# Own-row projections as products of high and low parts in a streaming encoder step on 8 cores

### What does this kernel compute?

```python
def mixing_block(h, a_conv_prev, a_s, b_conv_prev, b_h, c_s, w_in, ...):
    proj = h @ w_in
    splits = np.cumsum(IN_SIZES)[:-1].tolist()
    a_qkv, a_z, a_b, a_a, b_x, b_gate, c_q, c_f, c_i, c_g = jnp.split(proj, splits, axis=-1)
    qkv, a_conv_new = causal_dwconv(a_qkv, a_conv_prev, a_conv_w)
    q, k, v = [t.reshape(bsz, length, H_A, -1) for t in jnp.split(jax.nn.silu(qkv), 3, axis=-1)]
    ...
    o_a, a_s_new = gated_delta_rule(q, k, v.astype(f32), g, beta, a_s.astype(f32))
    o_a = rmsnorm(o_a, a_norm) * jax.nn.silu(a_z.astype(f32).reshape(bsz, length, H_A, DV_A))
    ...
    y_b = (hb * jax.nn.gelu(b_gate.astype(f32))).astype(dt)
    q_c = jax.nn.silu(c_q.astype(f32)).reshape(bsz, length, H_C, DK_C)
    ...
    o_c = rmsnorm(o_c, c_norm) * jax.nn.silu(c_g.astype(f32).reshape(bsz, length, H_C, DV_C))
    out = jnp.concatenate([o_a, y_b, o_c], axis=-1) @ w_out
```

### Which lines change?

The four own-row kinds join the kinds whose slots are split (in two pieces of 512 columns each, one for each step of q, bg_cq and z), and each of their fp32 steps becomes three fp32r matmuls. `XO` holds a high and a low copy of the own rows instead of their sum. The residual rows `x_pk` take the room that `XO` leaves behind, and so are loaded only after all own-row products are done. The scheduler's cost of a step of these kinds is changed, and `Parts` keeps its slices counting steps rather than list entries.

```diff
@@ -85,6 +85,7 @@
 
 
 NARROW = ("gates", "k", "v", "b_x", "c_f", "c_i")
+OWN_ROWS = ("q", "bg_cq", "z", "c_g")
 OUTS = [("gates", 0)] + [("b_x", i) for i in range(2)] + [("k", i) for i in range(4)] + [("v", i) for i in range(4)]
 OUTS += [(kind, i) for kind in ("c_f", "c_i") for i in range(2)] + [("q", 0), ("bg_cq", 0), ("z", 0), ("c_g", 0)]
 OUTS += [("w_k", 0), ("w_k", 1), ("w_v", 0), ("w_v", 1)]
@@ -116,7 +117,7 @@
 
 def splits(n):
 
-    return OUTS[SLOTS[n][0]][0] in NARROW + ("w_k", "w_v")
+    return OUTS[SLOTS[n][0]][0] in NARROW + OWN_ROWS + ("w_k", "w_v")
 
 
 
@@ -244,7 +245,7 @@
 
 MO_ORDER = (2, 0, 3, 1)
 
-STEP_COST = {"w_k": 1.4, "w_v": 1.4, "c_g": 0.43, "c_i": 0.7}
+STEP_COST = {"w_k": 1.4, "w_v": 1.4, "c_g": 0.35, "c_i": 0.7, "q": 0.7, "bg_cq": 0.7, "z": 0.7}
 
 
 def schedule():
@@ -263,7 +264,7 @@
                 low = []
             for m in [m for m in SPLIT if SPLIT_AFTER.get(m) == n]:
 
-                if OUTS[SLOTS[m][0]][0] in ("w_k", "w_v"):
+                if OUTS[SLOTS[m][0]][0] in OWN_ROWS + ("w_k", "w_v"):
                     low += [(x, m, piece, 2) for piece in range(2) for x in ("w", "low")]
                 else:
                     got += [("w", m, 0, 1), ("low", m, 0, 1)]
@@ -320,8 +321,20 @@
 
     q, bg, z, cg, wk = parts("q"), parts("bg_cq"), parts("z"), parts("c_g"), parts("w_k", 0)
     g, take = G_OF[("q", 0)], [[("take", G_OF[(kind, 0)])] for kind in ("bg_cq", "z", "c_g")]
-    q = q[:1] + [("hg_prep", 5)] + q[1:2] + [("hg_prep", 6)] + q[2:3] + [("hg_prep", 7)] + q[3:4] + [("hg_prep", 8)] + q[4:]
-    fill += q[:4] + [("mem", 0), ("mem", 1), ("mem_split", 0)] + q[4:8] + [("mem", 2), ("mem", 3), ("mem_split", 1)] + q[8:10] + [("mem", 4), ("mem", 5), ("mem_split", 2)] + q[10:]
+    class Parts(list):
+
+
+        def __getitem__(self, at):
+            no, got = -1, []
+            for x in self:
+                no += x[0] == "part"
+                if (at.start or 0) <= max(no, 0) < (at.stop or len(self)):
+                    got.append(x)
+            return got
+
+    q, bg, z, cg = (Parts(x) for x in (q, bg, z, cg))
+    q = Parts(q[:1] + [("hg_prep", 5)] + q[1:2] + [("hg_prep", 6)] + q[2:3] + [("hg_prep", 7)] + q[3:4] + [("hg_prep", 8)] + q[4:])
+    fill += q[:2] + [("mem", 0), ("mem", 1), ("mem_split", 0)] + q[2:4] + [("mem", 2), ("mem", 3), ("mem_split", 1)] + q[4:6] + [("mem", 4), ("mem", 5), ("mem_split", 2)] + q[6:]
     fill += turned("q")[0] + [("mem", 6), ("mem", 7), ("mem_split", 3)] + bg[:2] + [("turn", g)] + bg[2:4] + [("tap", g, 0)] + bg[4:5] + [("tap", g, 1)] + bg[5:6]
     fill += [("tap", g, 2)] + bg[6:7] + [("tap", g, 3)] + bg[7:] + turned("bg_cq")[0]
     fill += z[:2] + turned("bg_cq")[1][:1] + take[0] + z[2:3] + [("post", g)] + turned("bg_cq")[1][1:] + z[3:5] + [("l2sq", 4), ("rg_y",)] + z[5:]
@@ -410,7 +423,6 @@
             return ctx.enter_context(nc.semaphore(name))
 
 
-        x_pk = sb("x_pk", [P, 2, PACK])
         raw = sb("raw", [P, RAW, KC * P])
 
         ident = sb("ident", [P, P])
@@ -436,7 +448,12 @@
         tails = sb("tails", [P, 32])
 
 
-        XO = sb("XO", [P, KC, N])
+
+        own_ctx = ExitStack()
+        XO = sb("XO", [P, 2, KC, N], F32R, into=own_ctx)
+        own_ctx.close()
+        x_pk = sb("x_pk", [P, 2, PACK])
+        sb("x_pk_room", [P, 2 * KC * N - 2 * PACK])
         Kn = sb("Kn", [P, 2, D])
         Vn = sb("Vn", [P, 2, D])
         mstat = sb("mstat", [P, 16])
@@ -578,9 +595,7 @@
 
         def operand(kind, kk):
 
-            if kind in LATE:
-                return {"w_out": mixT, "w_o": qT, "down": F}.get(kind, xw)[:, kk, :]
-            return XO[:, kk, :]
+            return {"w_out": mixT, "w_o": qT, "down": F}.get(kind, xw)[:, kk, :]
 
         def packed(ap):
 
@@ -654,6 +669,7 @@
         mem_loaded = sem("mem_loaded")
         keep_loaded = sem("keep_loaded")
         own_loaded = sem("own_loaded")
+        packed_loaded = sem("packed_loaded")
         keys_loaded = sem("keys_loaded")
         values_loaded = sem("values_loaded")
         w_loaded = [sem(f"w_loaded{i}") for i in range(RAW + MORE_RAW)]
@@ -808,10 +824,13 @@
                     sp.dma_start(nat[:], mem_prompt.rearrange("(c p) d -> p c d", p=P)).then_inc(mem_loaded, 16)
                     sp.dma_start(memT[:], mem_cols).then_inc(mem_loaded, 16)
                 if n == 7:
-                    sp.dma_start(x_pk[:], x_own).then_inc(own_loaded, 16)
                     sp.dma_start(rows_q[N:N + PRE, :], state_a_conv[0, 0][:, 0:WIDE]).then_inc(own_loaded, 16)
                     sp.dma_start(Sc[:, 1], c_state).then_inc(state_loaded, 16)
                     sp.dma_start(heads(Sa[:, 1, :]), state_a_S.rearrange("h k v -> k h v")).then_inc(state_loaded, 16)
+                if n == FIRST_MEM + 4:
+
+                    sp.wait_ge(slot_done, FIRST_MEM)
+                    sp.dma_start(x_pk[:], x_own).then_inc(packed_loaded, 16)
                 if n in (9, 10):
 
                     to, src, loaded = ((Kn, cache_mem_k, keys_loaded), (Vn, cache_mem_v, values_loaded))[n - 9]
@@ -911,7 +930,10 @@
                         q.then_inc(*top_pe.did(3, "top1"))
                     return
                 else:
-                    q = mm(bank(BANK[g])[0:ROWS_OF[kind], 0:COLS[kind]], operand(kind, kk), by_k(buffer(n), kind)[:, k, :], begins, ends)
+                    o = bank(BANK[g])[0:ROWS_OF[kind], 0:COLS[kind]]
+                    mm(o, XO[:, 0, kk, :], wh, begins, False)
+                    mm(o, XO[:, 1, kk, :], wh, False, False)
+                    q = mm(o, XO[:, 0, kk, :], wl, False, ends)
                 if k == K_OF[kind] - 1:
                     q.then_inc(slot_done, 1)
 
@@ -945,7 +967,7 @@
                 pe.wait_ge(*rows_act.at(g, "rows"))
 
                 if kind == "q":
-                    pe.wait_ge(own_loaded, 16 * 2)
+                    pe.wait_ge(own_loaded, 16)
                     pe.wait_ge(const_ready, CONSTS)
                 if kind == "bg_cq":
                     pe.wait_ge(*tap_dve.at(0, "tap3"))
@@ -1450,7 +1472,7 @@
                     v.tensor_tensor(o[:, PART[1]], rest_bank(g)[:, PART[1]], o[:, PART[1]], ALU.add).then_inc(*res_dve.did(3, "add1"))
                     return
                 v.wait_ge(slot_done, LAST_SLOT[g] + 1)
-                v.wait_ge(own_loaded, 16 * 2)
+                v.wait_ge(packed_loaded, 16)
                 v.tensor_tensor(o, bank(BANK[g])[:, 0:PACK], o, ALU.add).then_inc(*res_dve.did(s, f"add{b}"))
 
             def xt(s, b):
@@ -2342,7 +2364,9 @@
             def own():
 
                 pool.wait_ge(*feed_dve.at(0, f"lo{KC - 1}"))
-                pool.tensor_tensor(XO[:], XH[:, :, N0:L].bitcast(F32), XL[:, :, N0:L].bitcast(F32), ALU.add).then_inc(*own_pool.did(0, "own"))
+                for i, x in enumerate((XH, XL)):
+                    q = pool.tensor_scalar(XO[:, i], x[:, :, N0:L].bitcast(F32), 1.0, None, ALU.mult)
+                q.then_inc(*own_pool.did(0, "own"))
 
             def post(g):
                 kind, i = OUTS[g]
```

### Where does the old version spend its time?

How to read it: one execution, slowest core, us unless ns; L and a number is a source line. 1 busy time by engine, 2 the same in 40 slices (tenths; PEclk the granted TensorE clock), 3 DMA queues, 4 the chain that set the end, 5 groups by cost and what they waited for, 6 DMA issues and landing times.

```text
span 403.4 us, 10827 instructions; the slowest of 8 cores (398.2 to 403.4 us)
## 1 busy us (share of the span) xinstructions
PE 380.7 (94%) x4578; PEld 280.9 (70%) x4578; DVE 215.1 (53%) x537; ACT 177.1 (44%) x364; POOL 134.9 (33%) x154
## 2 busy tenths in 40 slices
PE   1999999999999899999999889999999999999995
PEld 1867787788965467767688678676766777676773
DVE  0396989976879538666495322112321665665201
ACT  3664588689675442484805444062113110111021
POOL 1173677888335230028556967100000000000000
PEclk9999999999999899999999999999999999999999
DMA  7997613132003232379343997999999999999101
GB/s 194 303 311 236 246 66 104 53 106 71 36 2 108 70 115 84 106 253 317 117 149 102 280 376 269 300 338 309 333 341 338 323 329 329 341 333 343 63 3 39
DMA packets 23995, 82.08 MB, mean 203 GB/s; under 512 B 3270, under 2 KB 4326, under 8 KB 23820
## 3 DMA queue, kind: packets, MB, share of 16 engines
q1 hardware_dynamic: 22950, 78.56, 59.1%
q0 software_dynamic: 784, 2.82, 1.9%
q10 hardware_dynamic: 214, 0.03, 0.0%
HBM read 78.50 MB, written 2.89 MB: 202 GB/s over the span
## 4 chain that ended last, share of the span: by engine, by line
PE 75%; DVE 12%; ACT 6%; issue 4%; DMA 1%; POOL 1%; ACTq 0%; DVEq 0%
PE pg L840 58%; PE pm L840 12%; PE pg L960 2%; ACT L1844 1%; DMA t_kvT<-in_x_dram 1%; ACT t_tmp L1844 1%; POOL t_WL L2261 1%; DVE t_XL L1324 1%; ACT t_WH L1844 1%; PE pm L1147 1%; DVE t_tmp L1573 1%; DVE pg L1380 1%; DVE t_past L1311 1%; DVE t_xbT L1784 1%; DVE t_hE L1755 1%
## 5 line engine op out<-in xcount | busy, mean ns | idle before, releaser
L2261 POOL TENSOR_TENSOR t_WL<-t_raw,t_WH 128x512 fp32r<-128x512 f32 (+1 forms) x30 | 55.8, 1877 | 39.5 <-ACT t_WH L1844 39.2
L840 PE MATMUL pg<-t_more_raw,t_xw 128*32 128x128 f32 (+1 forms) x1056 | 62.2, 311 | 0.0
L840 PEld LDWEIGHTS pg<-t_more_raw,t_xw 128*32 128x32 f32 (+1 forms) x1056 | 42.4, 119 | 15.8 <-issue 5.2
L840 PE MATMUL pg<-t_XH,t_WH 128*128 128x512 f32 (+1 forms) x120 | 49.5, 412 | 1.0 <-DVE t_XL L1324 0.8
L840 PE MATMUL pg<-t_WH,t_XH 128*128 128x512 f32 x128 | 45.2, 413 | 3.8 <-DVE t_Kn L1334 1.7
L840 PE MATMUL pg<-t_XL,t_WH 128*128 128x512 f32 (+1 forms) x120 | 46.8, 390 | 0.0
L2430 POOL TENSOR_TENSOR t_yrow<-t_x_pk,t_w_final 128x384 f32<-128x384 f32 x1 | 1.0, 998 | 129.8 <-ACT t_yrow L1844 129.8
L840 PE MATMUL pg<-t_XH,t_WL 128*128 128x512 f32 x112 | 43.7, 390 | 0.0
L1844 ACT ACT_TABLE_LOAD x27 | 34.6, 1283 | 1.7 <-PEq L2557 1.3
L840 PEld LDWEIGHTS pg<-t_WH,t_XH 128*128 128x128 f32 x128 | 24.1, 188 | 10.3 <-issue 2.1
L840 PE MATMUL pg<-t_raw,t_XO 128*80 128x512 f32 (+1 forms) x64 | 29.6, 563 | 0.0
(11 more groups left out here) (328 smaller groups left out, 702.0 us busy)
## 6 DMA issues: line engine op xcount, KB each, us to landing
t_more_raw<-in_weights_dram SPq DMA_DIRECT2D x86, 512.0 KB, 14.1
t_raw<-in_weights_dram SPq DMA_DIRECT2D x48, 512.0 KB, 4.7
t_kvT<-in_x_dram SPq DMA_DIRECT2D x4, 512.0 KB, 8.8
t_tmp<-in_mem_prompt_dram SPq DMA_DIRECT2D x1, 1024.0 KB, 11.1
t_memT<-in_mem_cols_dram SPq DMA_DIRECT2D x1, 1024.0 KB, 13.5
t_Kn<-in_cache_mem_k_dram SPq DMA_DIRECT2D x1, 1024.0 KB, 6.5
t_Vn<-in_cache_mem_v_dram SPq DMA_DIRECT2D x1, 1024.0 KB, 7.3
out_dram<-t_Kn POOLq DMA_DIRECT2D x1, 1024.0 KB, 12.2
```

Source lines behind the costliest of these rows:

```text
L840: return pe.matmul(out, lhsT, rhs, start=start, stop=stop, skip_group_check=within)
L2261: q = pool.tensor_tensor(low_of(n)[:, m], buffer(n)[:, m], high_of(n)[:, m].bitcast(F32), ALU.subtract)
```

### How long did it take before?

| | before |
|---|---|
| median of 3 runs | 402.55 us (402.39 to 404.78) |
| profiled execution: its time | 405.3 us |
| its span on the slowest core | 403.4 us (cores 398.2 to 403.4) |
| TensorE matmul busy | 380.7 us (94%) |
| VectorE / ScalarE / GpSimd busy | 215.1 / 177.1 / 134.9 us (53 / 44 / 33%) |
| q, bg_cq, z, c_g on TensorE | 64 instructions from 121.2 to 184.4 us |

### What did the forecast say?

The prediction took TensorE to bound the kernel from 121 to 184 us. It summed 402.55 - 4.2 (shorter product steps) + 2.2 (given back for splitting) = 400.55 us, and predicted 400.5 us, range 396.5 to 406.5.

### What happened to the run time?

The kernel now needs 4.1% more time.

The changed kernel takes 420.03 us (median of 4 runs, 417.62 to 420.58) where the kernel before takes 402.71 us in the same runs. The ratio is 1.0407, 95% interval 1.0372 to 1.0443: slower by 4.1%, some 16.4 us. (Ratios here compare the means of undisturbed runs alone, of which the kernel with the product side alone, further down, has three of twelve. Where a time is worked out from a ratio, it is the ratio times 402.7 us.)

A forecast was written before the change was run, and what follows sets the result against it.

The forecast's parts named there:

- 4.2 us off TensorE: Own-row product steps: 24 wide steps save 0.15 us each, 3.6 us, and 8 narrow ones half each, 0.6 us.
- the splitting costs 2.2 us: Given back for mixer work queued behind copies or subtractions, and for slots used faster than GpSimd makes them before w_k.
- the prices of single instructions: Wide product step 0.80 us against 0.95; 28 splitting pieces at 1.297 us on GpSimd and 0.618 on ScalarE.
- the later load of the residual rows: Loading the residual rows later, like the kept high and low own rows, lies off the path.
- TensorE's saved time passes to the end: From 121 to 184 us TensorE bounds the kernel, so its gain moves the end and passes through to late stages.
- The average room on GpSimd and ScalarE: In a typical 10 us stretch ScalarE is busy 3.03 us and GpSimd 0.91, room for 17 and 36 us added.
- the full clock throughout: From 121 to 184 us, TensorE in a typical stretch is busy for all of 10.00 us at the full clock.
- The way to the other side: GpSimd's in-order list sets the pace: half of 14 slots cause a 1.3 us wait, 9.1 us lost; slower by over 1%: 0.20.

The follow-up runs named there:

- the kernel with the product side alone: Against the kernel before: own-row steps as three fp32r matmuls on stand-in columns, nothing of these slots split, old step costs, late residual load kept; ratio 1.0001, 402.7 us.

### Why was the prediction wrong?

**The outcome and its cause.** The kernel became 4.1% slower, 420.03 us, where 400.5 us (396.5 to 406.5) was forecast. The main cause is the work of splitting the 14 own-row slots, 28 copies of 512 columns on ScalarE and 28 subtractions on GpSimd: with each cut to 8 columns and nothing else changed, the ratio to before falls from 1.0407 to 1.0112, which is 11.9 us. The second cause is the new order that the scheduler makes of its smaller step costs: 4.2 us with the splitting whole (1.0407 to 1.0303 with the old costs) and 5.5 us with it cut (1.0112 to 0.9976). With the splitting cut and the old costs together, the kernel took 401.7 us (interval of the ratio 0.9952 to 1.0000): the two account for the whole loss. The steps of the prediction that failed are three: that 4.2 us off TensorE all reach the end, that the splitting costs 2.2 us, and that the order, which it did not price, costs nothing.

**Right: the prices of single instructions.** A step of the product was forecast at 0.80 us and took 0.78 to 0.87; before it was 0.95 to 1.01 between other work. In a row of two steps of 512 columns and two of 256 only 0.31 us was saved, 2.59 against 2.28 us, where 0.45 was reckoned. TensorE's busy time in the stretch of the own rows (from its first own-row step to its first step of w_k) fell by the 4 us that were forecast, from 59.65 to 55.57 us on one core once the splitting was cut and the order was the old one. The splitting was forecast at 36 us of GpSimd and 17 us of ScalarE and came to 36.6 and 17.4. Right as well, within 1.2 us: the later load of the residual rows lies off the path. From the first step of w_out to the end a core took 151.0 to 151.3 us before and 151.0 to 151.7 us in the changed kernel. The stretch from w_k to w_out, in which the load falls, took 67.5 to 68.1 us before, and 68.6 to 68.7 us with the splitting cut and the old order.

**Wrong, first: that TensorE's saved time passes to the end.** The step was that TensorE is busy for all of a stretch, so that 4.2 us taken off it move the end. On one core, with the splitting cut and the old order, TensorE was busy in the stretch of the own rows for 4.1 us less, but the stretch was only 2.0 us shorter, as it waited for 2.8 us in place of 0.7; 0.7 us more was lost in the next stretch. The kernel's time fell by 1.0 us (interval 0 to 1.9). In a kernel with the short products and no splitting at all no change could be measured (ratio 1.0001, 0.9957 to 1.0044, from three runs). The steps of fill stood between mixer tasks whose inputs come from VectorE, ScalarE and GpSimd; a shorter step covers less of that latency. An engine that is full because the list was laid out to fill it is not thereby the one limit.

**Wrong, second, and the larger: 2.2 us given back for the splitting.** It was 11.9 us. The average room on GpSimd and ScalarE was taken from a stretch at 150 us, where GpSimd was busy for 0.91 of 10 us; the stalls came between 120 and 140 us and around 190 us. That stretch was not typical of all: between 130 and 140 us TensorE, on the slowest core, was busy for 7.98 of 10 us at a granted clock of 0.83 before the change too. Between 120 and 130 us VectorE had been busy for 9.13 of 10 us already before the change, beside a full TensorE. The trace shows two ways in which the added work reached TensorE:

- Through VectorE. On the slowest core a product of 256 columns lasted 3.76 us while GpSimd ran one instruction after the other, and on another core the mean of this group was 925 ns; with GpSimd's subtractions cut to 8 columns it was 394 ns there, and the scans beside it went from 1072 to 713 ns. On the slowest core TensorE then waited for VectorE, 1.78 us at 127.84. The Trainium skill, on the page "SBUF — State Buffer", section "Who interferes with whom", says that a VectorE instruction with two SBUF inputs contends with a GpSimd instruction that reads SBUF, and that the order of issue decides which of them is blocked. The trace agrees on the first: both inputs of this product, `t_cbT` and `t_keepT`, lie in SBUF, and it ended 0.28 us after GpSimd's run of instructions did. It does not show the second: the product's record starts at 122.84, ahead of the subtraction's at 123.13, and yet the product was the one that was late.
- Through the order on ScalarE and GpSimd. At 190 us the evacuation of z stood behind four copies of weights on ScalarE, two of them new, and TensorE waited for it for 1.69 us. At 194 us it waited 1.70 us for `t_hK`, which stood behind four subtractions on GpSimd, two of them new.

Taken out alone, GpSimd's work gave back 5.9 us and ScalarE's 3.2 us, and the two together 11.9 us. So neither is the cause by itself. How far VectorE's stretching and GpSimd's own queue share the 5.9 us was not told apart.

**On top of the stalls, the clock.** On the slowest core TensorE was busy for 7.88 and 6.89 us of two stretches of 10, its granted clock fell towards the end of the second, and from 140 to 150 us it was 0.50, the lower level of 1.2 GHz; a product step took 1.50 us in place of 0.78. That is why this core lost most: its mean clock was 0.961. Even on the core that kept a mean of 0.990, whose span went from 398.5 to 411.9 us, the clock took back the gain. From the first own-row step to w_k it was 0.95 there, and TensorE was busy for 59.85 us, against 55.57 at full clock without the splitting and with the old order. The larger part of that core's loss is waiting, 11.6 us in place of 0.7 in this stretch. The prediction reckoned with the full clock throughout. With the splitting cut and the old order the cores' means were back at 0.989 to 1.000, so the clock went with the other two causes; no run held it apart.

**Left out: the new step costs.** The prediction did not price the change of the scheduler's estimates at all. The list of work differs little, yet it costs 4.2 to 5.5 us. With the splitting cut, the stretch from the first own-row step to w_k took 60.4 to 62.9 us with the new order (60.4 to 61.5 at full clock) and 58.4 to 59.0 us with the old one on seven of eight cores. From w_k to w_out it took 68.4 us on three cores, no more than with the old order, and 69.4 to 72.6 us on the other five. On two of these cores, with the same two waits there (1.84 and 2.5 us), it was 68.4 us at full clock and 72.6 us where the clock was 0.83 for 20 us and one more wait of 1.2 us came ahead of them. Which change in the order makes the waits stays open, as no run moved single tasks.

**The way to the other side** was named, GpSimd's in-order list, at 407.5 us, with seven waits of one piece each. The direction was right and the size less than a third: 5 us of loss where 16.4 us were measured. It priced each added piece as a delay once; left out were that it also stretches other engines' instructions, that the saved time does not all reach the end, and the order.

### What carries over to other kernels?

Before moving work to an engine with room, look at the room in every stretch in which the work will stand, and at the engine that is fullest there: here part of GpSimd's 36.6 us went in beside a VectorE that was busy for 9.13 of 10 us. Where a static list interleaves short tasks with fill, TensorE at 100% does not mean that cheaper fill is worth its time: 4.1 us less work in one stretch shortened it by 2.0 us, and the kernel by about 1.0 us. And a change of the estimates behind such a list is a change of its own, to be timed by itself: here it cost 4 to 5 us.

### What did the runs show of the hardware?

One VectorE instruction of 256 columns can last 0.38 or 3.76 us, by what GpSimd does beside it, and the profile books the whole as busy time: with GpSimd's subtractions cut to 8 columns none lasted over 0.41 us on three cores looked at. So VectorE's "9.75 of 10 us busy" in the changed kernel is in part waiting. Waits of 1 to 2 us, spread over 20 us, were followed on the slowest core by a stretch at half the clock; on core 5, with the same kernel and nearly the same waits, the granted clock was not below 0.89 in any stretch of 10 us between 90 and 270 us. The loss by the clock thus differs from core to core; the spans of one execution went from 411.3 to 418.8 us. How hard the clock is hit is not settled by the waits alone: with the same two waits of 1.84 and 2.5 us within 12 us, one core's clock was 0.83 for 20 us and another's stayed at 1.00.
